# Prompt attention by pairs of heads: another order of scores, turns, values and query products

## The diff under test

Scores are now computed for a whole pair at a time (its two heads alternating, block by block), between the two turns of the pair before. The second half of the query product of the pair after the next stands behind the second turn, the values behind it, and the first half of the query product one pair further behind the values. The query halves use bank 2 (one of them bank 3), the values bank 3 where they used bank 2. ScalarE's and VectorE's lists follow: four maxima, the second query half, two normalisations, the rest of the values, the next weights, the first query half. The first part of the sample scores alternates between the two key groups. Cut out below: the matching changes of bank numbers in round_o, rest_o and q_half_out, and the removed bodies of ScalarE's and VectorE's old lists.

```diff
--- before.py
+++ after.py
@@ -444,6 +444,9 @@
         def bank_a(g):
             return 3 * (g % 2)
 
+        def q_bank(m, c):
+            return 3 if (m, c) == (2, 0) else 2
+
         def ps2(slot, n=HT):
             return ps[:, 2 * slot:2 * slot + 2, 0:n]
 
@@ -828,32 +831,17 @@
                     return nc.tensor.matmul(ps[:, b0 + b // 2, c:c + hi - lo], q_p[p:p + 64, m, b * P:(b + 1) * P],
                                             kdup[p:p + 64, g, lo:hi], start=True, stop=True)
 
-                def scores(h):
-
-                    if h == 0:
+                def scores(p):
+
+                    if p == 0:
                         pe.wait_ge(std_made, 5)
                         pe.wait_ge(k_dup_made, 1)
-                    pe.wait_ge(dve_evac, evac(base["q"]))
+                    else:
+                        pe.wait_ge(exp_made, 4 * p)
+                    pe.wait_ge(dve_evac, evac(base["q"] + p))
                     for b in range(NBLK):
-                        ins = block_scores(h, b)
-                    ins.then_inc(scores_done, 1)
-
-                def scores_first(h):
-                    pe.wait_ge(exp_made, 2 * h - 3)
-                    pe.wait_ge(dve_evac, evac(base["q"] + h // 2))
-                    for b in range(2):
-                        ins = block_scores(h, b)
-                    ins.then_inc(scores_done, 1)
-
-                def scores_step(h):
-
-                    pe.wait_ge(exp_made, 2 * h - 1 if h + 1 < N_HEADS else 2 * h - 2)
-                    if h + 1 < N_HEADS:
-                        pe.wait_ge(dve_evac, evac(base["q"] + (h + 1) // 2))
-                    for b in range(2):
-                        ins = block_scores(h, 2 + b)
-                        if h + 1 < N_HEADS:
-                            ins = block_scores(h + 1, b)
+                        for a in range(2):
+                            ins = block_scores(2 * p + a, b)
                     ins.then_inc(scores_done, 1)
 
                 def turn(h):
@@ -870,7 +858,7 @@
 
                     pe.wait_ge(pt_ready, 2 * m + 2)
                     if m == 0:
-                        pe.wait_ge(dve_evac, evac(base["q"] + 1))
+                        pe.wait_ge(q_half_evac, 2)
                     else:
                         pe.wait_ge(att_ready, m)
                     g = m // 4
@@ -878,7 +866,7 @@
                         for t in ([0] if b == 0 else [2 * b - 1, 2 * b]):
                             kb = b if t == 2 * b else b - 1
                             for a in range(2):
-                                ins = nc.tensor.matmul(ps[64 * a:64 * a + 64, 2, b * P:(b + 1) * P],
+                                ins = nc.tensor.matmul(ps[64 * a:64 * a + 64, 3, b * P:(b + 1) * P],
                                                        v_tok[:, kb, 64 * g:64 * g + 64],
                                                        pt[a][:, t * P:(t + 1) * P],
                                                        start=t in (0, 2 * b - 1), stop=t == 2 * b)
@@ -886,43 +874,47 @@
 
                 j0 = base["q"]
 
-                def q_half(i):
-
-                    j, c = j0 + 2 + i // 2, i % 2
+                def q_half(m, c):
+
+                    j = j0 + m
                     o, width = BLOCKS[c]
                     if c == 0:
                         pe.wait_ge(lo_made, j + 1)
+                        if m == 1:
+                            slot_free(pe, j)
+                        elif m > 2:
+                            pe.wait_ge(dve_evac, evac(j - 1))
+                    elif m == 2:
                         pe.wait_ge(dve_evac, evac(j - 1))
                     else:
-                        pe.wait_ge(q_half_evac, i // 2 + 1)
+                        pe.wait_ge(q_half_evac, m)
                     for k in range(KD):
                         hi, lo = xs_tile(k)
                         for n, (a, b) in enumerate(((w_hi, hi), (w_hi, lo), (w_lo, hi))):
-                            ins = nc.tensor.matmul(ps[:, 3, 0:width], wv(a, j % 2, k), halves(b, o, width),
+                            ins = nc.tensor.matmul(ps[:, q_bank(m, c), 0:width], wv(a, j % 2, k), halves(b, o, width),
                                                    start=k == n == 0, stop=k == KD - 1 and n == 2)
                     ins.then_inc(q_half_done if c == 0 else job_done, 1)
 
-                for m in range(2):
-                    slot_free(pe, j0 + m)
-                    job(j0 + m, (j0 + m) % 2, KD, xs_tile, cut=BLOCKS,
-                        ready=(lambda k: (xs_ready, 2 * KD + k + 1)) if m == 0 else None,
-                        order=NORD if m == 0 else range(KD),
-                        inside=(5, (lambda: stats(4), lambda: scores(0))[m]))
-                scores(1)
+                slot_free(pe, j0)
+                job(j0, j0 % 2, KD, xs_tile, cut=BLOCKS, ready=lambda k: (xs_ready, 2 * KD + k + 1), order=NORD,
+                    inside=(5, lambda: stats(4)))
+                q_half(1, 0)
+                scores(0)
+                q_half(1, 1)
+                q_half(2, 0)
                 pe.wait_ge(v_tok_made, 1)
-                q_half(0)
-                scores_first(2)
-                for h in range(N_HEADS + 1):
-                    if h + 2 < N_HEADS:
-                        scores_step(h + 2)
-                    if h == N_HEADS:
+                for p in range(KD):
+                    turn(2 * p)
+                    if p + 1 < KD:
+                        scores(p + 1)
+                    turn(2 * p + 1)
+                    if p + 2 < KD:
+                        q_half(p + 2, 1)
+                    if p == KD - 1:
                         sample_scores(0)
-                    if h >= 2 and h % 2 == 0:
-                        values(h // 2 - 1)
-                    if h < N_HEADS:
-                        turn(h)
-                    if h + 1 < 2 * (KD - 2):
-                        q_half(h + 1)
+                    values(p)
+                    if p + 3 < KD:
+                        q_half(p + 3, 0)
 
 
 
@@ -948,23 +940,31 @@
             def sample_scores(s):
 
 
-                for g in range(N_KV):
-                    if s == 0:
-                        pe.wait_ge(exp_made, 2 * (N_HEADS - 1 + g))
-                    elif g == 0:
-                        pe.wait_ge(pt_ready, N_HEADS)
-                    else:
-                        pe.wait_ge(att_ready, KD)
-                    if s == g == 0:
-                        pe.wait_ge(att_loaded, 16 * 5)
+                def one(g, b):
                     r = slice(64 * g, 64 * g + 64)
-                    for b in range(4 * s, 4 * s + 4):
-                        bank, c = (4, 0)[g] + b // 2, (b % 2) * NKEY
-                        q = q_s[r, b, :]
-                        nc.tensor.matmul(ps[r, bank, c:c + WINDOW], q, kc[r, b, :], start=True, stop=True)
-                        ins = nc.tensor.matmul(ps[r, bank, c + WINDOW:c + NKEY], q, kdup[r, g, SEQ:NT],
-                                               start=True, stop=True)
-                    ins.then_inc(sample_scored, 1)
+                    bank, c = (4, 0)[g] + b // 2, (b % 2) * NKEY
+                    q = q_s[r, b, :]
+                    nc.tensor.matmul(ps[r, bank, c:c + WINDOW], q, kc[r, b, :], start=True, stop=True)
+                    return nc.tensor.matmul(ps[r, bank, c + WINDOW:c + NKEY], q, kdup[r, g, SEQ:NT],
+                                            start=True, stop=True)
+
+                if s == 0:
+                    pe.wait_ge(att_loaded, 16 * 5)
+                    pe.wait_ge(exp_made, 2 * N_HEADS)
+                    for b in range(4):
+                        for g in range(N_KV):
+                            ins = one(g, b)
+                            if b == 3:
+                                ins.then_inc(sample_scored, 1)
+                else:
+                    for g in range(N_KV):
+                        if g == 0:
+                            pe.wait_ge(pt_ready, N_HEADS)
+                        else:
+                            pe.wait_ge(att_ready, KD)
+                        for b in range(4, 8):
+                            ins = one(g, b)
+                        ins.then_inc(sample_scored, 1)
             def turn_sample(s):
 
                 pe.wait_ge(sample_prob, s + 1)
@@ -1340,27 +1340,30 @@
                 round_y(KD - 1)
             def attention():
                 act.wait_ge(misc_loaded, 32)
+                def copy_pt(h):
+                    act.wait_ge(prob_turned, h + 1)
+                    if h >= 2:
+                        act.wait_ge(pv_done, h // 2)
+                    nc.scalar.activation(pt[h % 2][:, 0:512], ps[:, 6, :], ACT.Copy)
+                    nc.scalar.activation(pt[h % 2][:, 512:7 * P], ps[:, 7, 0:3 * P], ACT.Copy).then_inc(pt_ready, 1)
+
                 prep_next(base["q"])
...
+                for h in range(2):
+                    exponentials(h, 0)
```

(60 more changed lines are left out.)

## The computation

```python
D_MODEL, SEQ, HEAD_DIM, N_HEADS, N_KV, WINDOW = 1024, 512, 64, 16, 2, 128

def window_attention(q, k, v, q_pos, k_pos, sinks):
    ...
    s = jnp.einsum('bnqkgd,bnskd->bnkgqs', qg, k).astype(jnp.float32) * (HEAD_DIM ** -0.5)
    ...
    s = jnp.where(valid[:, None, None], s + bias, NEG)
    sink = sinks.astype(jnp.float32).reshape(N_KV, GROUP)[:, :, None, None]
    m = jnp.maximum(jnp.max(s, axis=-1, keepdims=True), sink)
    p = jnp.exp(s - m)
    p = p / (jnp.sum(p, axis=-1, keepdims=True) + jnp.exp(sink - m))
    o = jnp.einsum('bnkgqs,bnskd->bnqkgd', p.astype(v.dtype), v)
    return o.reshape(b, n, tq, N_HEADS * HEAD_DIM)

def trunk(x, rg_h0, rg_buf0, cache_k, cache_v, p):
    ...
            q = hn @ p['attn_w_q'][j]
            if cache_k is None:
                o = prompt_window_attention(q, k_att, v_att, p['attn_sinks'][j])
            else:
                o = sample_window_attention(q, k_att, v_att, p['attn_sinks'][j])
            y = o @ p['attn_w_o'][j]
```

## Where the time went without the edit

| | before |
|---|---|
| median of 3 runs | 1974.85 us |
| the profiled execution's own time | 1981.43 us |
| its span in the trace | 1979.4 us |
| TensorE busy | 1935.4 us (98%) |
| VectorE busy | 1401.1 us (71%) |
| ScalarE busy | 960.9 us (49%) |
| GpSimd busy | 133.3 us (7%) |
| mean granted TensorE clock | 0.992 |
| the chain that ended last, TensorE's share | 91% |

### Profiler output for the unedited kernel

The page is one execution under the profiler, slowest core; times in us unless marked ns, Lnnn a source line. Parts: engine busy times, 40 slices in busy tenths (PEclk is TensorE's granted clock), DMA queues, the critical chain, the costliest instruction groups (busy, mean ns, idle before and its releaser), DMA issues.

```text
span 1979.4 us, 35207 instructions
## 1 busy us (share of the span) xinstructions
PE 1935.4 (98%) x14489; PEld 1913.9 (97%) x14489; DVE 1401.1 (71%) x2054; ACT 960.9 (49%) x1507; POOL 133.3 (7%) x167
## 2 busy tenths in 40 slices
PE   6999999999999999999999999999998999999998
PEld 5999999999999999999999999999887999999997
DVE  7768568678878677478786784785674785774864
ACT  7535335437756345245564452453454663552542
POOL 0000000002200000000010000000110000000000
PEclk9999999999999999999999999999997999999999
DMA  5536345322235365355333553553110353543541
GB/s 170 160 118 184 99 139 160 107 76 75 86 110 144 95 173 152 106 164 150 107 107 111 176 145 102 149 162 109 54 44 12 97 165 112 160 139 109 165 122 59
DMA packets 80207, 241.12 MB, mean 122 GB/s; under 512 B 9104, under 2 KB 15536, under 8 KB 80032
## 3 DMA queue, kind: packets, MB, share of 16 engines
q1 hardware_dynamic: 65152, 188.31, 27.1%
q0 software_dynamic: 13312, 48.66, 12.8%
q10 hardware_dynamic: 1584, 1.90, 0.3%
HBM read 190.52 MB, written 3.69 MB: 98 GB/s over the span
## 4 chain that ended last, share of the span: by engine, by line
PE 91%; DVE 4%; ACT 3%; issue 1%; DMA 0%; ACTq 0%; DVEq 0%
PE ps L606 48%; PE ps L579 37%; PE ps L901 1%; PE ps L828 1%; PE ps L981 1%; PE ps L881 1%; PE ps L865 1%; DVE gw_f L1818 0%; DVE w_lo L1483 0%; DMA x<-xT 0%; ACT xs_hi L1199 0%; ACT gw_f L1385 0%; DVE ps L2023 0%; PE ps L964 0%; ACT w_hi L1035 0%
## 5 line engine op out<-in xcount | busy, mean ns | idle before, releaser
L606 PE MATMUL ps<-xs_hi,gw 128*128 128x288 f32 x4928 | 994.3, 296 | 18.7 <-DVE gw L1483 17.0
L606 PEld LDWEIGHTS ps<-xs_hi,gw 128*128 128x128 f32 x4928 | 794.5, 188 | 21.0 <-DVE gw L1483 18.3
L606 PE MATMUL ps<-xs_lo,gw 128*128 128x288 f32 x2464 | 727.8, 295 | 0.0
L1483 DVE TENSOR_TENSOR gw<-raw,gw 128x1024 fp32r<-128x1024 f32 (+1 forms) x352 | 382.2, 1091 | 121.2 <-ACT gw L1046 65.0
L606 PEld LDWEIGHTS ps<-xs_lo,gw 128*128 128x128 f32 x2464 | 463.4, 188 | 0.3
L579 PE MATMUL ps<-act_hi,w_hi 128*128 128x288 f32 x1648 | 352.5, 296 | 0.7 <-DVE w_lo L1483 0.7
L579 PE MATMUL ps<-act_lo,w_hi 128*128 128x288 f32 x1648 | 352.7, 296 | 0.0
L579 PE MATMUL ps<-act_hi,w_lo 128*128 128x288 f32 x1648 | 352.4, 295 | 0.0
L1035 ACT ACTIVATE w_hi<-raw 128x1024 fp32r<-128x1024 f32 (+1 forms) x140 | 141.3, 1009 | 350.2 <-PE ps L579 346.5
L579 PEld LDWEIGHTS ps<-act_hi,w_hi 128*128 128x128 f32 x1648 | 265.3, 189 | 0.9 <-issue 0.9
L579 PEld LDWEIGHTS ps<-act_lo,w_hi 128*128 128x128 f32 x1648 | 265.4, 189 | 0.0
(11 more groups left out here) (218 smaller groups left out, 2158.9 us busy)
## 6 DMA issues: line engine op xcount, KB each, us to landing
raw<-w_gu SPq DMA_DIRECT2D x176, 512.0 KB, 4.1
raw<-raw POOLq DMA_DIRECT2D x87, 512.0 KB, 4.5
raw<-w_gu SPq DMA_DIRECT2D x87, 256.0 KB, 4.5
raw<-w_dn SPq DMA_DIRECT2D x32, 512.0 KB, 3.7
raw<-w_dn SPq DMA_DIRECT2D x32, 384.0 KB, 3.2
raw<-w_dn SPq DMA_DIRECT2D x32, 320.0 KB, 2.9
raw<-w_rec SPq DMA_DIRECT2D x20, 512.0 KB, 3.3
raw<-w_dn SPq DMA_DIRECT2D x32, 192.0 KB, 3.1
```

Of the source, the lines that this page charges most:

```text
L606: ins = nc.tensor.matmul(ps[:, bank, 0:HT], gv(wt, w)[:, 0, p * P:(p + 1) * P], xb(xt, p, b)[:, 0, :], start=start and i == n == 0, stop=s ...
L1483: nc.vector.tensor_tensor(out, a, b, ALU.subtract).then_inc(made, 1)
```

## On the chip

Change in run time: -0.68%.

| | before | after |
|---|---|---|
| median | 1975.25 us (4 runs, 1974.11 to 1977.15) | 1961.97 us (4 runs, 1961.04 to 1962.85) |
| span of the profiled execution | 1979.4 us | 1960.8 us |
| TensorE busy | 1935.4 us | 1925.9 us |
| VectorE busy | 1401.1 us | 1400.4 us |
| mean granted clock | 0.992 | 0.995 |

The ratio is 0.9932, with an interval of 0.9915 to 0.9949: 13.3 us less. The two spans differ by 18.6 us, because the profiled execution of the kernel before was a long one (1981.43 us with a mean granted clock of 0.992, where timed executions of that kernel mostly show 0.994 to 0.996); sizes at the end of attention are therefore not taken from this pair of traces alone.

A forecast was written before the change was run, and what follows sets the result against it. TensorE makes up nearly the whole chain, so its idle time is kernel time, with VectorE as limit at about 10 us per period. The terms 6.6 + 1.2 + 5 = 12.8 us gave 1962 us, range 1954 to 1971 us.

The forecast's parts named there:

- First term: Middle of prompt attention: TensorE's six waits for VectorE's query write go, about 6 x 1.1 = 6.6 us.
- Second term: First pair's scores: two heads scored alone at 1.71 us each, against 1.10 us when alternating, give 1.2 us.
- Third term: End of prompt attention: last query half fills softmax waits at low clock, sample scores alternate; 5 us, a guess (2 to 10).
- VectorE as the limit: Prompt attention, per period: VectorE needs about 10 us against TensorE's 12.05 us without its wait; fits with little to spare.
- the way to a loss: Prompt attention: VectorE's strict order adds 1.5 us before six turns, slow clock stretches 3 us; 1979 us; chance of slower 0.04.

## Afterwards

### Why the prediction was right

The prediction was 1962 us, by 12.8 us less; the kernel took 1961.97 us. The direction and the mechanism were right. All three terms of the sum were mis-sized, the second and third by more than a microsecond and a half, and that their errors nearly cancelled to the microsecond is luck.

**The main cause.** In the middle of attention TensorE no longer waits for anything. The kernel before left it idle six times, 6.9 us in all, until VectorE had written the query half that the next scores read; after the change the period of a pair is 11.67 us of unbroken TensorE work instead of 13.14 to 13.26 us. Of the 1.5 to 1.6 us that a pair saves, about 1.1 are this wait and 0.44 the shorter scores. What does it is the query product's lead, together with lists of the other two engines that match it: with the lead taken back, the lists moved to match, and pairs and alternating scores kept, each pair's scores wait for the query write again (0.97 to 1.08 us), the period is 13.0 us, and the kernel takes 1977.9 us, 1.0004 of the time before. TensorE's waits in attention are then 21.1 us in place of 7.0 us, 14.1 us more and as much as the time lost against the kernel after; 4.77 us of them stand before the first turn.

**First term, 6.6 us for the six waits: right as a mechanism, 1.2 us too high as a sum.** All six went, 6.9 us. A new one came, 1.53 us before the first pair's scores, which leaves 5.4 us. VectorE's reciprocal of the normalisation and the first query write stand ahead of these scores:

```profile
1394.77 3.76 DVE rstd L1738
```

TensorE had 6.39 us of query products between the normalisation's statistics and these scores before the change, and 4.5 us after it, which no longer cover the two. The prediction had looked at steady periods only.

**Second term, 1.2 us for scores: too small; it was 4.8 us.** It counted only the first pair, whose heads were scored one alone. But every pair gains: two score steps of 1.10 and 1.06 us have become one of 1.72 us. In the chain up to the second turn of the sixth pair, scores shrink from 17.3 us to 12.1 us; the 17.3 us hold half a head more, some 0.4 us (a quarter of a pair's 1.72), so that the gain for the same work is 4.8 us. The Trainium skill, "TensorEngine Tiling (Array Packing)", section Tiling Modes, says that changing the tiling mode drains TensorE, and that different tiles can work in parallel. One score step in place of two per pair agrees with the first, though no run here separates it; the second is borne out by 2.48 us for a pair without alternation against 1.72 us with it.

**The stretch that both terms cover.** From the statistics' matmuls (1394.22 us before, 1392.99 after) to the second turn of the sixth pair (1484.49 and 1469.13) TensorE needed 90.27 us before and 76.14 us after:

```profile
1394.22 0.97 PE ps L713 x4
...
1484.49 0.93 PE ps L865 x7
...
1392.99 0.98 PE ps L716 x4
...
1469.13 0.91 PE ps L853 x7
```

With the 3.54 us of the last query half and the 0.4 us of half a head's scores, which by then only the kernel before had done, 76.14 becomes 80.1 us, 10.2 us less than before. The clock was 1.00 throughout. 6.9 - 1.5 + 4.8 accounts for it.

**Third term, 5 us for the end of attention, where TensorE waits for the softmax at a low clock: too high.** Of the 13.3 us measured, 13.3 - 10.2 = 3.1 us are left for it. With extra matmuls in both kernels that kept the clock at 1.00, the traces of that end show the same 3.1 us. The prediction, which called the term a guess, gave 2 us for a clock that falls as long as before and 10 us for one that does not fall; in the traces the clock fell for about 7 us in place of 20, and even with the clock held the gain there was far from 10 us. The rows that it went by come from the profiled execution of the kernel before, which was 6 us longer than the median; keeping the clock at 1.00 saved the timed median of that kernel only 1.9 us.

**VectorE as the limit: it fits, as said.** The prediction put VectorE at about 10 us of work in a pair's period and feared, as the way to a loss, a wait of 1.5 us before each of six turns. VectorE is busy 8.24 us of 10 in the middle and still waits there for TensorE, 13.4 us in 60. The feared waits did not come; one turn, that of the seventh pair, waits 0.8 us. That TensorE and not VectorE sets the period is shown by scores without alternation: 0.76 us more per pair made the period 0.74 us longer. How narrow the order is was underrated, though: the same lead in the old per-head lists, with the weights in another place of them, made the kernel 15 us slower (1992.06 us), because VectorE stood at a weight whose first part was not there, with the query write behind it in its list; the waits for that write came to 10.7 us, and the clock fell after them (0.83 in 1450 to 1460 us).

What stays open: whether the lead needs the order by pairs at all, or would pay in the old order with the weights at a better place, which no run tried; and why a head scored alone at the start of the kernel before took 1.71 us, when two heads in a row take 2.48 us in the kernel after.

### What to carry to other kernels

Where an engine works in program order and a product is read right behind its evacuation, give the product a lead, with work between it and its reader that waits for nothing; then write out the lists of the other engines for one period, and check that no item that may have to wait stands ahead of one that the busiest engine needs. An experiment that takes one wait away can bring in a larger one elsewhere: look at what the wait turned into before concluding anything from the time. And check a profiled execution's own time against the timed median before taking the size of a term from it.

### What the runs showed of the hardware

In the profiled execution of the kernel before, the granted clock stood at 0.50 (1.2 GHz of 2.4) from about 1493 to 1513 us, after a stretch in which TensorE was partly idle (busy 3.80 and 3.94 us of 5 in 1480 to 1490 us, and 2.33 us of 4 in 1489 to 1493 us). Single operations took nearly twice as long under it, 3.25 us against 1.68 us for a pair's values. From the second turn of the sixth pair (1484.49 us) to the products behind attention (1538.44 us) this execution took 53.95 us; with extra matmuls that held the clock at 1.00 (2.4 GHz) the same work took 47.19 us, 6.8 us less. Behind three of the five groups of extra matmuls TensorE still waited (0.18, 0.26 and 0.98 us), so these took no time of the kernel; the other two took about 0.7 and 1.2 us. So 20 us at the low clock cost between 6.8 and some 8.7 us. The two ends of that stretch in the kernel before, without extra matmuls:

```profile
1484.49 0.93 PE ps L865 x7
...
1538.44 31.59 PE ps L579 x237
```

The Trainium skill, "TensorE: Matmul & The Clock Gate", section Terms, prices throttled time at one minus the granted ratio, an estimate of about 10 us for these 20 us. The measurement above is lower, and it decides; TensorE was busy for only 16.3 of the 20 us.

With the extra matmuls the timed median fell by less, 1.9 us. This fits timed executions that were shorter than the profiled one by some 5 us to begin with and showed a higher mean clock (0.994 to 0.996 against 0.992), though where in an untraced execution the clock was low is not on record.

Alternating two heads of 64 partitions brought a pair's scores from 2.48 to 1.72 us, a factor of 1.44, less than the 2 that two heads fully side by side would give.
